# Query weights of later heads from VectorE to GpSimd, and GpSimd's key split ahead of its output product

## The diff under test

The sign of the rotated half moves from the weights into the sine rows of the table `q_scale`, so that the weights are plain copies of the columns, exchanged in halves. The weights of heads 0 and 1 stay with VectorE; those of heads 2 to 7 are made by GpSimd in step 7, in three copies and three subtractions. In GpSimd's step the key split stands ahead of the output product; the low part of the queries stays behind it.

```diff
-    q_scale[NOPE + ROPE:, :LAT] = sin.T
+    q_scale[NOPE + ROPE:, :LAT] = (sin * sign).T
...
+    def head_columns(h):
+
+        u, c0 = h % 2, h * (NOPE + ROPE)
+        yield wq[:, u, :, 0:NOPE + ROPE], wq_low[:, u, :, 0:NOPE + ROPE], wq_raw[:, :, c0:c0 + NOPE + ROPE]
+        for a2 in range(2):
+            cols = slice(NOPE + ROPE + 16 * a2, NOPE + ROPE + 16 * a2 + 16)
+            src = wq_raw[:, :, c0 + NOPE + 16 * a2:c0 + NOPE + 16 * a2 + 16]
+            yield (wq[:, u, :, cols].rearrange("p k (f e) -> p k f e", e=8),
+                   wq_low[:, u, :, cols].rearrange("p k (f e) -> p k f e", e=8),
+                   src.rearrange("p k (f e) -> p k f e", e=8)[:, :, ::-1, :])
...
+            def head_weights(h):
+
+                own_done()
+                done["wq_ready"] = l * HEADS + h + 1
+                filled(pool, l, "attn", attn[("q", h - 2, 2)])
+                for hi, lo, src in head_columns(h):
+                    ins = g.tensor_copy(hi, src)
+                ins.then_inc(S("wq_high"), 1)
+                pool.wait_ge(S("wq_high"), l * HEADS + h + 1)
+                for hi, lo, src in head_columns(h):
+                    ins = g.tensor_tensor(lo, src, hi.bitcast(F32), ALU.subtract)
+                ins.then_inc(S("wq_ready"), 1)
...
+                for kind, hh, i in beside(s):
+                    if kind == "k":
+                        k_split(hh, i)
                 if group:
                     gated(*group)
                 for kind, hh, i in beside(s):
                     if kind == "q":
                         q_low(hh, i)
-                    else:
-                        k_split(hh, i)
+                h, j = divmod(s, TT)
+                if j == 7 and h + 2 < HEADS:
+                    head_weights(h + 2)
...
-                h, j = divmod(s, TT)
-                if j == 7 and h + 2 < HEADS:
-                    head_weights(h + 2)
-                    head_weights_low(h + 2)
```

More of the change, by code:

```diff
@@ L1331, in _ @@
             ins.then_inc(S("lat_ready"), 1)
[L1333 to L1344, removed]
-                ins.then_inc(S("wq_high"), 1)
[L1347 to L1363, removed]
+            low_done(dve, NCH * KF * (l + 1))
+            for h in range(2):
+                for hi, lo, src in head_columns(h):
+                    ins = v.tensor_copy(hi, src)
+                ins.then_inc(S("wq_high"), 1)
             def pool_edges(kt):
@@ L1422, in _ @@
                     .then_inc(bank_free[b], 1)
-            head_weights_low(0)
-            head_weights_low(1)
+            for h in range(2):
+                dve.wait_ge(S("wq_high"), l * HEADS + h + 1)
+                for hi, lo, src in head_columns(h):
+                    ins = v.tensor_tensor(lo, src, hi.bitcast(F32), ALU.subtract)
+                ins.then_inc(S("wq_ready"), 1)
             for n in range(4):
```

## The program it belongs to

```python
q = (_rmsnorm(q_lat, w['q_norm_g']) @ w['w_q_up']).reshape(B, L, N_HEADS, QK_NOPE + QK_ROPE)
q_nope, q_rope = q[..., :QK_NOPE], q[..., QK_NOPE:]
...
cos, sin = rope
q_rope = _apply_rope(q_rope, cos[:, None, :], sin[:, None, :])   # x * cos + _rot_half(x) * sin
...
kv = (ckv_all @ w['w_kv_up']).reshape(B, Lk, N_HEADS, QK_NOPE + V_DIM)
k_nope, v = kv[..., :QK_NOPE], kv[..., QK_NOPE:]
k = jnp.concatenate([k_nope, broadcast(kr_all)], axis=-1)
o = _block_attention(q_full, k, v)                              # softmax(q k^T * Dq**-0.5) v
yc = (o * jax.nn.silu(c_z)) @ w['w_br_c']
```

## Baseline

| | before |
|---|---|
| device time, median of 3 (range) | 2217.21 us (2217.01 to 2218.97) |
| profiled execution: own time, span of its trace | 2216.42 us, 2214.3 us |
| busy: PE, DVE, ACT, POOL | 96%, 49%, 40%, 33% |
| query weights of one head on DVE, medians: cast, 4 scalings, subtraction, 4 scaled subtractions | 539, 4 x 160, 775, 4 x 162 ns |
| key split on POOL, chunks of 512: cast, subtraction (medians) | 603, 1264 ns |

### Profiler output for the unedited kernel

The page is one execution under the profiler, slowest core; times in us unless marked ns, Lnnn a source line. Parts: engine busy times, 40 slices in busy tenths (PEclk is TensorE's granted clock), DMA queues, the critical chain, the costliest instruction groups (busy, mean ns, idle before and its releaser), DMA issues.

```text
span 2214.3 us, 36107 instructions
## 1 busy us (share of the span) xinstructions
PE 2133.8 (96%) x13185; PEld 2033.8 (92%) x13185; DVE 1074.1 (49%) x2775; ACT 887.3 (40%) x2223; POOL 732.0 (33%) x656
## 2 busy tenths in 40 slices
PE   6999999999999999999999999999999999999997
PEld 4899888888899999999989998888888999999997
DVE  2441268888764668663162314888886111120213
ACT  2421267787831212113152214787787122111312
POOL 1323133443422234333441312343443123433242
PEclk9999999999999999999999999999999999999999
DMA  9811000000353333324255100000014111111232
GB/s 280 266 30 31 26 1 1 2 1 2 121 156 86 93 84 101 81 64 144 73 194 163 40 1 25 2 1 1 2 35 171 48 37 48 43 46 39 63 124 86
DMA packets 194622, 155.68 MB, mean 70 GB/s; under 512 B 8636, under 2 KB 186000, under 8 KB 193424
## 3 DMA queue, kind: packets, MB, share of 16 engines
q1 hardware_dynamic: 194448, 153.38, 22.6%
HBM read 124.89 MB, written 28.48 MB: 69 GB/s over the span
## 4 chain that ended last, share of the span: by engine, by line
PE 85%; DVE 6%; ACT 4%; issue 3%; DMA 1%; POOL 0%; SPq 0%; DVEq 0%; POOLq 0%; ACTq 0%
PE ps L1625 24%; PE ps L1627 23%; PE ps L1626 23%; PE ps L1817 5%; PE ps L1842 3%; PE ps L1843 2%; DVE partmax L1467 1%; DVE probsT L1480 1%; ACT probs L834 1%; PE ps L1635 1%; ACT probsT L850 1%; DMA raw<-in_w_mod 1%; PE ps L1860 1%; DVE xn_high L1226 1%; PE ps L1821 1%
## 5 line engine op out<-in xcount | busy, mean ns | idle before, releaser
L1625 PE MATMUL ps<-xn_high,split_br 128*128 128x384 f32 x1584 | 531.7, 336 | 0.0
L1627 PE MATMUL ps<-xn_high,split_br 128*128 128x384 f32 x1584 | 529.4, 334 | 0.0
L1626 PE MATMUL ps<-xn_low,split_br 128*128 128x384 f32 x1584 | 529.3, 334 | 0.0
L967 ACT ACTIVATE sigmoids<-ps 128x384 f32<-128x384 f32 x144 | 70.4, 492 | 613.1 <-PE ps L1627 613.1
L1009 POOL TENSOR_TENSOR split_br<-raw,split_br 128x1024 fp32r<-128x1024 f32 x82 | 198.0, 2416 | 320.4 <-ACT split_br L695 320.4
L1626 PEld LDWEIGHTS ps<-xn_low,split_br 128*128 128x128 f32 x1584 | 297.5, 188 | 0.0
L1625 PEld LDWEIGHTS ps<-xn_high,split_br 128*128 128x128 f32 x1584 | 297.4, 188 | 0.0
L1627 PEld LDWEIGHTS ps<-xn_high,split_br 128*128 128x128 f32 x1584 | 297.4, 188 | 0.0
L1480 DVE TENSOR_TENSOR probsT<-ps,probsT 128x384 fp32r<-128x384 f32 x384 | 213.3, 556 | 74.9 <-ACT sum_inv_rows L857 36.4
L834 ACT ACTIVATE probs<-ps,negmax 128x384 f32<-128x384 f32 (+1 forms) x400 | 229.7, 575 | 38.2 <-DVE negmax L1473 37.6
L850 ACT ACTIVATE probsT<-ps 128x384 fp32r<-128x384 f32 x384 | 188.8, 492 | 67.7 <-PE ps L1817 40.3
(11 more groups left out here) (228 smaller groups left out, 4156.8 us busy)
## 6 DMA issues: line engine op xcount, KB each, us to landing
raw<-in_w_in SPq DMA_DIRECT2D x74, 512.0 KB, 4.0
raw<-in_w_mod SPq DMA_DIRECT2D x48, 512.0 KB, 5.3
park_high<-xn_high SPq DMA_DIRECT2D x6, 1536.0 KB, 6.2
park_low<-xn_low SPq DMA_DIRECT2D x6, 1536.0 KB, 10.6
xn_high<-park_high SPq DMA_DIRECT2D x2, 4608.0 KB, 15.9
rows<-in_x_sample SPq DMA_DIRECT2D x16, 512.0 KB, 6.9
raw<-in_w_out SPq DMA_DIRECT2D x16, 512.0 KB, 6.6
rows_mid<-rows SPq DMA_DIRECT2D x9, 512.0 KB, 2.6
```

The source lines that it names most:

```text
L1625: mm(out, wh, xh, start=first, stop=False)
L1626: mm(out, wh, xl, start=False, stop=False)
L1627: return mm(out, wl, xh, start=False, stop=last)
```

## On the chip

The edit cost 0.70% of the run time.

The changed kernel is slower: three runs took 2232.0 to 2234.3 us against a median of 2217.2 us before. The ratio is 1.0070 with a 95% interval of 1.0055 to 1.0084, or 12 to 19 us. A fourth run, at a granted clock of 0.751 where the others had 0.994 or 0.995, took 2632.6 us and is left out of the ratio. The profiled execution took 2234.28 us, its span 2232.5 us.

A forecast was written before the change was run, and what follows sets the result against it. TensorE, busy for 96% of the span, was taken as the bound, so only its gaps could shrink. A 4.2 us loss at step 4 against 3.6 us gained at head changes summed to +0.6 us: 2218 us, between 2205 and 2230.

The forecast's parts named there:

- VectorE without the weights gains 0.47 us per head change, 5.6 us in all: Head changes: moving query weights off VectorE's chain of waits saves 0.47 us each, twelve times, 5.6 us.
- The earlier key split could give 0.75 us per head change: Next head's first score matmul: an earlier split could remove its idle time, up to 14 x 0.75 = 10.5 us.
- ScalarE would write `sum_inv_rows` 1.0 us late at both steps: Steps 4 and 6: the output product behind the split ends later, delaying ScalarE's write by some 1.0 us.
- ScalarE's later gaps would absorb 0.7 of the 1.0 us at step 4, so that 0.3 us is lost: Step 4: ScalarE's later gaps take up about 0.7 us of the delay, leaving 14 x 0.3 = 4.2 us lost.
- At step 6 the late product eats most of the split's gain, and with the weights' gain 0.3 us is left per head change: Step 6 and head change: about 0.3 us gained at each of 12 head changes, 3.6 us.
- GpSimd's weight work falls into its wait: GpSimd: its new weight work, some 2 us, fits into its 4.8 us wait.
- The strongest way to the other side: Step 4: ScalarE's 1.0 us isn't absorbed; 14 us come back, less 3.6, giving 2228 us; slower had chance 0.37.

## Review

### Why the prediction was right in its parts and wrong in its sum

The prediction was 2218 us, no change, between 2205 and 2230 us; the kernel took 2232 to 2234 us and was slower by 0.70%. The main cause is the new order of GpSimd's work at step 4 of each head: the key split ahead of the output product makes ScalarE wait 1.17 us (32.7 us in 28 waits over both places) before it may write `sum_inv_rows`, and each of the 14 waits at step 4 lengthens the head by 1.27 us, 17.8 us in all (17.4 us when the 14 places are added up). With the order put back the kernel took 2213.3 us, and with the early split kept but ScalarE's wait removed it took 2200.4 us.

- **VectorE without the weights gains 0.47 us per head change, 5.6 us in all: right in its mechanism, too large.** The time from the next head's first score matmul to the next addition into `mixed_out` was compared after head 5, with weights (5.18 us), and after head 6, without (4.71 us). That control mixed in a second difference, between odd and even heads. After head 4, which makes the same weights, the kernel before takes 1583.29 - 1578.23 = 5.06 us (5.06 or 5.07 us after heads 0, 2 and 4 of both layers, 5.17 to 5.19 us after heads 1, 3 and 5):

```profile
1578.23 0.41 PE L1625 MATMUL ps<-kT,qT 128*128 128x384 f32 x1 [0.75 <-issue]
...
1583.29 0.42 DVE L1501 TENSOR_TENSOR mixed_out<-ps,mixed_out 64x256 f32<-64x256 f32 x1
```

With the weights on GpSimd and the split put back behind the product it takes 4.71 us after head 4 and 4.81 us after head 5:

```profile
1575.63 0.41 PE L1625 MATMUL ps<-kT,qT 128*128 128x384 f32 x1 [0.75 <-issue]
...
1580.34 0.42 DVE L1505 TENSOR_TENSOR mixed_out<-ps,mixed_out 64x256 f32<-64x256 f32 x1
...
1615.25 0.41 PE L1625 MATMUL ps<-kT,qT 128*128 128x384 f32 x1 [0.77 <-issue]
...
1620.06 0.43 DVE L1505 TENSOR_TENSOR mixed_out<-ps,mixed_out 64x256 f32<-64x256 f32 x1
```

So the weights cost 0.35 to 0.37 us per head change, about 4.3 us in all, and about 0.1 us of the 0.47 belonged to the odd head. With only that part of the change the kernel gained 4.7 us by the ratio, 3.9 us by the medians. The 2.6 us of instructions taken from VectorE would have been a poor guide, and the price isn't fixed either: with the split ahead of the product the same weights cost 0.71 us from ScalarE's key copy of step 6 to that of step 4 in the next head (31.50 us with them on VectorE, 30.79 us on GpSimd).

- **The earlier key split could give 0.75 us per head change: right in its mechanism, too small, and not paid out.** TensorE's group of waits for it fell from 11.7 to 1.2 us, and the score matmul began 1634.04 - 1630.29 = 3.75 us after the key copy of step 6 instead of 1618.23 - 1613.49 = 4.74 us. But TensorE then waited 0.96 us at the next transpose in head 5, for VectorE's copy, which waited for `sum_inv_rows`. With that wait of ScalarE removed too, the time from the key copy of step 6 to that of step 4 in the next head fell by 0.95 us against the kernel with the split put back (30.62 to 29.67 us).
- **ScalarE would write `sum_inv_rows` 1.0 us late at both steps: right, a little small.** It waited 1.17 us on average.
- **ScalarE's later gaps would absorb 0.7 of the 1.0 us at step 4, so that 0.3 us is lost: this step failed.** Nothing was absorbed: 1.27 us were lost for a wait of 1.18. ScalarE's gaps there, of 0.37, 0.38 and 0.24 us up to the next key copy, were not slack. Each ended with work of TensorE. TensorE itself was held by the late `sum_inv_rows`, since VectorE frees the bank of the turned probabilities only after it, and the next transpose needs that bank; it waited 1.21 us there. So TensorE's work came later by the same amount, and ScalarE's gaps stood again, as 0.54, 0.38 and 0.24 us. The first of them changed its place, from ahead of the middle key copy to behind it.
- **At step 6 the late product eats most of the split's gain, and with the weights' gain 0.3 us is left per head change: right as a sum.** The trace has 0.21 us (31.00 to 30.79 us between these key copies). But the late product ate more than the split's gain: with the split put back behind the product 0.38 us was gained there, so the early split by itself lost 0.17 us. With the split ahead at step 6 alone the kernel took 2214.9 us, 0.11% faster than before, and 2213.3 us with it behind at both steps.
- **GpSimd's weight work falls into its wait: right.** The copies took 0.65 us and the subtractions 1.02 us per head, and no engine is listed as waiting for them.
- **The strongest way to the other side, 2228 us if step 4 absorbs nothing, is what happened.** It was priced at 1.0 us per head, and the runs showed 1.27 us, which puts the time above 2228 us.

### What to carry to other kernels

A gap on an engine absorbs a delay only if what ends the gap doesn't depend on the delayed work itself. Follow the releaser of each gap back: where it comes to the late instruction by way of a buffer or a bank, the gap moves along and absorbs nothing.

When work is moved ahead on an engine that runs in order, list what the engine signals behind it and who waits for those signals. Here ScalarE waited for the signal at the end of a product of two instructions, while it needed only the first of them; with the product cut there and the wait put on the first, the same early split made the kernel 0.79% faster than before instead of 0.70% slower.

### What the runs showed of the hardware

Two of VectorE's weight instructions, the cast and the first subtraction, took about twice as long beside a busy GpSimd. The timeline of VectorE in the kernel before, head 5, while GpSimd ran the key split's subtraction (until 1618.13 us) and then the product's first half (1618.39 to 1619.17 us):

```profile
1617.70 0.55 DVE L1339 CAST wq_head<-wq_raw 128x192 fp32r<-128x192 f32 x1
...
1618.60 0.78 DVE L1352 TENSOR_TENSOR wq_head_low<-wq_raw,wq_head 128x192 fp32r<-128x192 f32 x1
```

The same two instructions in the same kernel, for head 0, where GpSimd ran nothing:

```profile
161.93 0.25 DVE L1339 CAST wq_head<-wq_raw 128x192 fp32r<-128x192 f32 x1
...
277.96 0.34 DVE L1352 TENSOR_TENSOR wq_head_low<-wq_raw,wq_head 128x192 fp32r<-128x192 f32 x1
```

The cast took 0.55 against 0.25 us and the subtraction 0.78 against 0.34. Over the whole kernel before, the 12 casts beside GpSimd's work took 0.53 to 0.55 us and the 4 without it 0.24 to 0.25, the 12 subtractions 0.77 to 0.78 us and the 4 without it 0.34 to 0.35. In head 5 each of the two ended 0.12 to 0.21 us after the instruction of GpSimd that it ran beside. The Trainium skill, "SBUF — State Buffer", section "Who interferes with whom", says that VectorE's casts, in a mode that uses both of its ports, and its instructions with two inputs in SBUF contend with GpSimd for a shared pair of ports, and that this pair is an exclusive lock. These rows agree with it in that VectorE's instruction ended only after GpSimd's; no run here shows which ports were in use.
